# Attention's filler work in pieces, finer waits at the merge, and another order of the last layer's norms, in a two-layer mixer

## The diff under test

1. Fillers of attention are now (kind, index, k0, k1), and a unit can be done in two pieces in two steps. Layer 0's full steps keep chunks 0 to 5, and the steps that had no filler take chunks 6 and 7. The last gate unit begins ahead of the second transposes of the last step. In layer 0's head projections, unit 5 has its first two chunks ahead of the rotation's matmul.
2. The first merge waits for each joined chunk (`cat_ready`) and no longer for all eight.
3. The merge signals after each branch. VectorE multiplies two branches and adds them before it waits for the third.
4. Norms of 256 tokens (the last layer's second, and the final one): the last chunk's squares are not added into ssq by VectorE but summed by TensorE with a second accumulating matmul. The mean is taken after chunk 3 and spread after chunk 5 in the last layer's second norm; a square root of one element is computed earlier on ScalarE.
5. In norms 4 and 5 (the last layer's mixer and second norm) the scaled chunks lie wholly or for two of three in PSUM banks, and are made two ahead.

```diff
-        nk0, nk1, nq0, nq1, nv0, nv1 = (("head", FILL0 + i) for i in range(6))
-        g0, g1, g2 = (("gate", j) for j in range(3))
+        def unit_of(kind, at):
+            return lambda k0, k1: (kind, at, k0, k1)
+        def vt(c):
+            return "vt", c, 0, DC
+        nk0, nk1, nq0, nq1, nv0, nv1 = (unit_of("head", FILL0 + i) for i in range(6))
+        g0, g1, g2 = (unit_of("gate", j) for j in range(3))
         if l == DEPTH - 1:
-            return [([nk0], [nk1]), ([nq0], [nq1]), ([nv0], [("vt", 1)]), ([nv1], [("vt", 2)]), ([g0], []), ([g1], []), ([g2], [])]
-        return [([nk0], [nk1]), ([], []), ([nq0], []), ([], []), ([nq1], []), ([], []),
-                ([nv0], [("vt", 1)]), ([nv1], [("vt", 2)]), ([g0], []), ([], []), ([g1], []), ([], []), ([g2], [])]
+            return [([], [nk0(0, 8)], [nk1(0, 8)]), ([], [nq0(0, 8)], [nq1(0, 8)]), ([], [nv0(0, 8)], [vt(1)]), ([], [nv1(0, 8)], [vt(2)]),
+                    ([], [g0(0, 8)], []), ([], [g1(0, 8)], []), ([g2(0, 4)], [g2(4, 8)], [])]
+        return [([], [nk0(0, 8)], [nk1(0, 6)]), ([], [nk1(6, 8)], []), ([], [nq0(0, 6)], []), ([], [nq0(6, 8)], []),
+                ([], [nq1(0, 6)], []), ([], [nq1(6, 8)], []), ([], [nv0(0, 8)], [vt(1)]), ([], [nv1(0, 8)], [vt(2)]),
+                ([], [g0(0, 6)], []), ([], [g0(6, 8)], []), ([], [g1(0, 6)], []), ([], [g1(6, 8)], []), ([g2(0, 2)], [g2(2, 8)], [])]
+    def bank7_units(l):
+        return [(kind, at) for step in between(l) for part in step for kind, at, k0, k1 in part if k0 == 0]
     def fillers(l):
-        return [u for a, b in between(l) for u in a + b if u[0] in ("head", "gate")]
+        return [u for u in bank7_units(l) if u[0] in ("head", "gate")]
...
         cols = slice(SEQ * v, SEQ * v + SEQ)
-        return bank[:, START_BANKS[d][v], cols] if k == 0 and d < len(START_BANKS) else tmp[:, d % 3, cols]
+        if k == 0 and d < len(START_BANKS):
+            return bank[:, START_BANKS[d][v], cols]
+        if k == 4 and d % 3 < 2:
+            return bank[:, (4, 7)[d % 3], cols]
+        if k == 5:
+            return bank[:, (4, 6, 7)[d % 3], cols]
+        return tmp[:, d % 3, cols]
...
-    MEAN_AT = {2 * TOK: 1, TOK + SEQ: 2, 2 * SEQ: 1}
-    SPREAD_AT = {2 * TOK: 3, TOK + SEQ: 4, 2 * SEQ: 4}
+    def sums_before(k):
+        return DC * (k - 1) - max(k - 5, 0)
+    def last_direct(k, m):
+        return norm_tokens(k) == SEQ and isinstance(m, int) and m == DC - 1
+    MEAN_AT = {2 * TOK: 1, TOK + SEQ: 2, 2 * SEQ: 3}
+    SPREAD_AT = {2 * TOK: 3, TOK + SEQ: 4, 2 * SEQ: 5}
...
-        def square_at(M, Q, par, m, n):
+        def square_at(M, k, par, m, n):
             act.wait_ge(S("x_done"), M + 1)
-            wait(act, S("ssq_added"), Q - 1)
+            wait(act, S("ssq_added"), sums_before(k) + m - 1)
             act.activation(sq[:, par, 0:n], x[:, bass.ds(m, 1), 0:n].rearrange("p a n -> p (a n)"), ACT.Square).then_inc(S("sq_ready"), 1)
...
             last.then_inc(S("first_hi_done"), 1)
+        def load_root():
+            act.activation(rsum[:, 0, 0:1], eps_col[:, 0:1], ACT.Sqrt)
...
+                if half == 1 and nxt == 6:
+                    load_root()
                 ahead = 2 if half == 1 and n == SEQ else 1
...
                         if half == 1:
-                            square_at(m0 + c + i * 2, DC * (nxt - 1) + c + i * 2, c, c + i * 2, norm_tokens(nxt))
+                            square_at(m0 + c + i * 2, nxt, c, c + i * 2, norm_tokens(nxt))
                             if nxt < 6:
...
-                kind, at = u
+                kind, at, _, k1 = u
+                if k1 < DC:
+                    return
                 if kind == "head":
...
-            for p, (before, after) in enumerate(between(l)):
+            for p, (middle, before, after) in enumerate(between(l)):
                 for up in (0, 1):
...
             hi(ph, 0, 1)
+            if norm_tokens(k) == SEQ:
+                load_root()
             for m in range(DC):
                 hi(p_, q % 2, q // 2)
-                square_at(out_step(l, 0) + m, DC * (k - 1) + m, m % 2, m, norm_tokens(k))
-                first_scaled(k, m)
+                if last_direct(k, m):
+                    first_scaled(k, m)
+                    square_at(out_step(l, 0) + m, k, m % 2, m, norm_tokens(k))
+                else:
+                    square_at(out_step(l, 0) + m, k, m % 2, m, norm_tokens(k))
+                    first_scaled(k, m)
             norm(k, following(key))
...
-        def add_squares(Q, par, n):
-            dve.wait_ge(S("sq_ready"), Q + 1)
-            wait(dve, S("ssq_added"), Q)
+        def add_squares(k, m, par, n):
+            if last_direct(k, m):
+                return
+            dve.wait_ge(S("sq_ready"), DC * (k - 1) + m + 1)
+            wait(dve, S("ssq_added"), sums_before(k) + m)
             dve.tensor_tensor(ssq[:, 0:n], ssq[:, 0:n], sq[:, par, 0:n], ALU.add).then_inc(S("ssq_added"), 1)
...
             scaled(0)
+            done = 1
             for d in range(DC):
                 q = DC * k + d
-                if d + 1 < DC:
-                    scaled(d + 1)
+                ahead = 2 if k >= 4 and d else 1
+                while done < min(DC, d + ahead + 1):
+                    scaled(done)
+                    done += 1
                 dve.wait_ge(S("u_hi_done"), q + 1)
...
                         if half == 1:
-                            add_squares(DC * (nxt - 1) + c + i * 2, c, norm_tokens(nxt))
+                            add_squares(nxt, c + i * 2, c, norm_tokens(nxt))
                             if nxt < 6:
...
             NP = len(js) // 2
-            for p, (before, after) in enumerate(between(l)):
+            for p in range(NP + 1):
                 for up in (0, 1):
...
             def body(i):
-                dve.wait_ge(S("sig_ready"), 3 * MG0 + 3 + i * 3)
+                def gated(j):
+                    dve.wait_ge(S("sig_ready"), 3 * MG0 + j + 1 + i * 3)
+                    gates = first_sig(j, n) if isinstance(i, int) and i == 0 else sig[:, j, 0:n]
+                    return dve.tensor_tensor(tmp[:, j, 0:n], bank[:, 3 + j, 0:n], gates, ALU.mult)
+                for j in range(2):
+                    dve.wait_ge(S("branch_done"), 2 * MG0 + j + 1 + i * 2)
+                    last = gated(j)
+                last.then_inc(S("two_gated"), 1)
+                dve.wait_ge(S("two_gated"), MG0 + 1 + i)
+                dve.tensor_tensor(tmp[:, 3, 0:n], tmp[:, 0, 0:n], tmp[:, 1, 0:n], ALU.add).then_inc(S("sum_step"), 1)
                 dve.wait_ge(S("w_used"), finished(phases[key], 3, 0, i, 1))
-                for j in range(3):
-                    gates = first_sig(j, n) if isinstance(i, int) and i == 0 else sig[:, j, 0:n]
-                    last = dve.tensor_tensor(tmp[:, j, 0:n], bank[:, 3 + j, 0:n], gates, ALU.mult)
-                last.then_inc(S("prod_done"), 1)
+                gated(2).then_inc(S("prod_done"), 1)
                 dve.wait_ge(S("prod_done"), MG0 + 1 + i)
-                dve.tensor_tensor(tmp[:, 3, 0:n], tmp[:, 0, 0:n], tmp[:, 1, 0:n], ALU.add).then_inc(S("sum_step"), 1)
                 dve.wait_ge(S("sum_step"), 2 * MG0 + 1 + i * 2)
...
                 update(finished(phases[l, "wo"], m % 2, m // 2), wo_bank(m), m, k, late_tokens(l))
-                add_squares(DC * k + m, m % 2, norm_tokens(k + 1))
+                add_squares(k + 1, m, m % 2, norm_tokens(k + 1))
                 first_split(k + 1, m)
...
+        def token_sums(k):
+            direct = last_direct(k, DC - 1)
+            pe.wait_ge(S("ssq_added"), sums_before(k + 1))
+            for a in range(norm_tokens(k) // P):
+                last = pe.matmul(bank[:, 4, a:a + 1], ssq[:, P * a:P * a + P], ones_mean[:, 0:1], start=True, stop=not direct)
+                if direct:
+                    if a == 0:
+                        pe.wait_ge(S("sq_ready"), DC * k)
+                    last = pe.matmul(bank[:, 4, a:a + 1], sq[:, 1, P * a:P * a + P], ones_mean[:, 0:1], start=False, stop=True)
+            return last
         def mean_square(k):
-            pe.wait_ge(S("ssq_added"), DC * k)
-            for a in range(norm_tokens(k) // P):
-                last = pe.matmul(bank[:, 4, a:a + 1], ssq[:, P * a:P * a + P], ones_mean[:, 0:1], start=True, stop=True)
-            last.then_inc(S("ms_ready"), 1)
+            token_sums(k).then_inc(S("ms_ready"), 1)
...
-            def unit_part(idx, at, part):
-                n = head_tokens(l, HEAD[idx][0])
-                slot, g, _ = ph.at(idx, 0)
-                pe.wait_ge(S("w_lo_ready"), 2 * g + 1 + part)
-                for kk in range(LO_SPLIT * part, LO_SPLIT * part + LO_SPLIT):
+            def part_of(ph, j, per, n, at, k0, k1):
+                slot, g, _ = ph.at(j, 0, 0, per)
+                for kk in range(k0, k1):
+                    if kk in (k0, LO_SPLIT):
+                        pe.wait_ge(S("w_lo_ready"), 2 * g + (2 if kk >= LO_SPLIT else 1))
```

(39 more changed lines are left out.)

## The program it belongs to

```python
for l in range(2):
    x = x + 0.5*mx[2]*swiglu(modulate(rms_norm(x, norm_ffn1[l]), mx[0], mx[1]), ffn1_w_in[l], ffn1_w_out[l])
    h = ...                                   # the same for the context, with mh
    ux, uh = modulate(rms_norm(x, norm_mix[l]), mx[3], mx[4]), ...
    yx, yh = token_mixer(ux, uh, ...)         # below
    x = x + mx[5]*yx
    x = x + 0.5*mx[8]*swiglu(modulate(rms_norm(x, norm_ffn2[l]), mx[6], mx[7]), ffn2_w_in[l], ffn2_w_out[l])
return rms_norm(x, final_norm)

def token_mixer(...):
    f, gq, gk, gv, nq, nk, nv, gate = split(u @ w_in)   # 1792 + 3*1024 columns
    y_f = fourier_mix(f) @ w_fourier                    # 256 channels  -> 1024
    y_g = gqa(rope(rms(gq)), rope(rms(gk)), gv) @ w_gqa_out   # 512 channels
    y_n = neighbourhood_attention(nq, nk, nv, ...) @ w_na_out # 256 channels
    return (sig(gate_f)*y_f + sig(gate_g)*y_g + sig(gate_n)*y_n) @ w_o
```

## Baseline

| | |
|---|---|
| median of 3 runs | 2008.56 us (2006.93 to 2010.17) |
| profiled execution's own time | 2008.89 us |
| its span in the profile | 2007.1 us |
| granted TensorE clock, mean | 0.997 of full speed |
| PE busy | 1960.2 us (98%) |
| PEld busy | 1585.7 us (79%) |
| DVE busy | 812.1 us (40%) |
| ACT busy | 656.4 us (33%) |
| POOL busy | 1007.0 us (50%) |
| chain that ended last | PE 92%, DVE 5%, issue 1%, ACT 1% |

### Profiler output for the unedited kernel

How to read it: one execution, slowest core, us unless ns; L and a number is a source line. 1 busy time by engine, 2 the same in 40 slices (tenths; PEclk the granted TensorE clock), 3 DMA queues, 4 the chain that set the end, 5 groups by cost and what they waited for, 6 DMA issues and landing times.

```text
span 2007.1 us, 28479 instructions
## 1 busy us (share of the span) xinstructions
PE 1960.2 (98%) x10115; PEld 1585.7 (79%) x10115; DVE 812.1 (40%) x1336; ACT 656.4 (33%) x1035; POOL 1007.0 (50%) x835
## 2 busy tenths in 40 slices
PE   7999999999999999999999999999999899999998
PEld 4777777787667888878877887787778777997887
DVE  4222122367762214623122354221224765466455
ACT  4212112243443223412211243122113444444434
POOL 2544444443113445445544445454445532987997
PEclk9999999999999999999999999999999999999999
DMA  9654654342112323553354236524523521655664
GB/s 335 221 171 164 218 184 157 114 139 83 43 43 74 102 86 105 167 180 114 117 167 131 72 113 213 172 87 147 171 82 93 155 74 54 184 172 151 186 187 137
DMA packets 413705, 279.28 MB, mean 139 GB/s; under 512 B 25474, under 2 KB 398716, under 8 KB 406188
## 3 DMA queue, kind: packets, MB, share of 16 engines
q1 hardware_dynamic: 401996, 206.79, 34.7%
q10 hardware_dynamic: 11520, 71.05, 9.5%
q0 software_dynamic: 96, 0.16, 0.0%
HBM read 276.92 MB, written 1.05 MB: 138 GB/s over the span
## 4 chain that ended last, share of the span: by engine, by line
PE 92%; DVE 5%; issue 1%; ACT 1%; DMA 0%; POOL 0%; SPq 0%; DVEq 0%; ACTq 0%
PE bank L1497 25%; PE bank L1498 25%; PE bank L1499 25%; PE bank L1506 4%; PE bank L1618 3%; PE bank L1505 3%; PE bank L1921 1%; PE bank L1874 1%; PE bank L1939 1%; DVE tmp L1020 1%; PE bank L1504 1%; DVE u_lo L1026 1%; DMA tok_rows<-in_ctx 0%; PE bank L1793 0%; PE bank L1605 0%
## 5 line engine op out<-in xcount | busy, mean ns | idle before, releaser
L551 POOL TENSOR_TENSOR w_lo<-w_raw,w_hi 128x512 fp32r<-128x512 f32 (+2 forms) x816 | 993.8, 1247 | 954.8 <-ACT w_hi L587 954.3
L1497 PE MATMUL bank<-u_hi,w_hi 128*128 128x512 f32 (+1 forms) x1704 | 634.6, 372 | 6.9 <-DVE u_lo L1026 5.1
L1499 PE MATMUL bank<-u_hi,w_lo 128*128 128x512 f32 (+1 forms) x1704 | 626.2, 368 | 0.0
L1498 PE MATMUL bank<-u_lo,w_hi 128*128 128x512 f32 (+1 forms) x1672 | 617.9, 370 | 0.0
L587 ACT ACTIVATE w_hi<-w_raw 128x1024 fp32r<-128x1024 f32 (+2 forms) x408 | 382.8, 969 | 187.7 <-PE bank L1499 160.2
L1497 PEld LDWEIGHTS bank<-u_hi,w_hi 128*128 128x128 f32 x1704 | 321.6, 189 | 86.4 <-DVE hf L1163 21.0
L1499 PEld LDWEIGHTS bank<-u_hi,w_lo 128*128 128x128 f32 x1704 | 321.5, 189 | 53.7
L1498 PEld LDWEIGHTS bank<-u_lo,w_hi 128*128 128x128 f32 x1672 | 315.6, 189 | 51.3 <-issue 0.2
L1163 DVE TENSOR_TENSOR hf<-bank,sg 128x512 f32<-128x512 f32 (+1 forms) x85 | 53.2, 626 | 537.0 <-ACT sg L709 534.7
L709 ACT ACTIVATE sg<-bank 128x512 f32<-128x512 f32 (+1 forms) x85 | 46.4, 545 | 637.9 <-PE bank L1499 573.4
L1497 PE MATMUL bank<-h_hi,w_hi 128*128 128x512 f32 (+1 forms) x539 | 209.3, 388 | 0.0
(11 more groups left out here) (210 smaller groups left out, 2006.0 us busy)
## 6 DMA issues: line engine op xcount, KB each, us to landing
w_raw<-in_ffn_w_in SPq DMA_DIRECT2D x172, 512.0 KB, 3.7
mod_w<-in_mod_w ACTq DMA_DIRECT2D x56, 1024.0 KB, 6.9
w_raw<-in_w_in SPq DMA_DIRECT2D x68, 512.0 KB, 3.6
w_raw<-in_ffn_w_out SPq DMA_DIRECT2D x64, 384.0 KB, 2.9
w_raw<-in_ffn_w_out SPq DMA_DIRECT2D x64, 320.0 KB, 2.8
mod_first<-in_mod_w SPq DMA_DIRECT2D x8, 1024.0 KB, 11.7
mod_w<-in_mod_w ACTq DMA_DIRECT2D x16, 512.0 KB, 5.1
w_raw<-in_w_o SPq DMA_DIRECT2D x16, 512.0 KB, 3.3
```

The lines of the kernel that those rows point to most:

```text
L551: pool.tensor_tensor(w_lo[:, slot, k0:k1, :], w_raw[:, slot, k0:k1, :], w_hi[:, slot, k0:k1, :].bitcast(F32), ALU.subtract).then_inc(S("w_ ...
L1497: pe.matmul(dst, w_hi[:, slot, kk, :], hi_, start=start, stop=False)
L1498: pe.matmul(dst, w_hi[:, slot, kk, :], lo_, start=False, stop=False)
L1499: return pe.matmul(dst, w_lo[:, slot, kk, :], hi_, start=False, stop=stop)
```

## Timing with the edit

Change in run time: -0.61%.

The kernel took 1997.14 us (1995.92 to 1998.33, 5 runs) against 2008.67 us before; the ratio is 0.9939, with a 95% interval of 0.9925 to 0.9952. It is faster, by 11.5 us. The profiled execution took 1996.06 us; its span is 12.8 us shorter than that of before.

The account below looks back on a forecast made before the run. Bound by TensorE or the chain feeding it, so only idle gaps can be won: 4 + 3 + 2.9 + 1.5 + 0.7 + 2.5 + 1 + 0.4 = 16 us, taken as 13 us. Forecast 1995.5 us, range 1990 to 2003.

Parts of the forecast that it names:

- TensorE is bound by itself, and only idle gaps can be won: Whole kernel: TensorE is busy 98% of the span, so only its waits, about 43 us, can be won back.
- Fillers: Attention and head projections: quarter units win 4 us, the split last gate unit 3 us, the early part before a rotation 0.7 us.
- The unit split around a rotation: Layer 0's head projections: the early part of a unit ahead of a rotation gives 0.7 us.
- The split last gate unit: Second transposes of both layers' last attention steps: it stands in front and takes 3 of their 3.7 us of waits.
- the quarter units: Layer 0's attention, empty steps: six matmuls ahead of the products with the values cover five waits of 4.4 us; counted 4 us.
- the quarters come out of steps that do not wait there: Layer 0's attention: the full steps giving up quarters have no such wait, so 4 of 4.4 us count as gain.
- Waits per joined chunk: First merges: waiting for joined chunks one by one lets 21 matmuls cover the last subtraction, 2.9 us.
- Branch sums: End of the last merge: a product and an addition fewer, so its 1.5 us wait goes.
- The last layer's norms: Mixer's norm gains 1 us, second norm 2.5 us, from a shorter VectorE chain and remainders falling from 1.50 to 0.40 us.
- The end: End of the kernel: one addition fewer and two small matmuls more, 0.4 us gained.
- The discount from 16 to 13 us: Whole sum: some of the 16 us comes back as short waits behind the moved work, so 13 us is taken.
- The path by which the kernel would have become slower: Full steps: softmax and weight splitting end last, 19 steps lose 1 us each, giving 2014 us; slower had chance 0.03.

## Review

### Why the prediction held, and which of its terms did not

**The outcome.** The kernel got 11.5 us faster (2008.67 to 1997.14 us, ratio 0.9939, 0.9925 to 0.9952), because TensorE, 98% busy, was given work or finer waits in the gaps of its two attentions, its first merges and two norms. Its idle time fell by 10.9 us in the profiles. Putting the parts back one at a time, with half-speed stretches of the clock taken out, priced them: the fillers in pieces, with the head-projection unit split around a rotation, 5.9 us, the waits per joined chunk 3.05 us, the last layer's norms 1.56 + 1.15 - 0.5 = 2.2 us, the branch sums 0.1 us. That is 11.3 us of the 12.8 us between the two profiled spans, and 9.0 us of it are the fillers and the waits per joined chunk, gaps in and around attention. Most of the rest is the clock: 1.2 GHz stretches of 3.4 us, two in the profile before (the granted clock in them 0.51 and 0.50) and one after.

**TensorE is bound by itself, and only idle gaps can be won: right.** Stages that the change left alone kept their length to 0.1 us over 800 us. The forecast put all of TensorE's waiting at about 43 us; the profile has 46.9 us idle (2007.1 less 1960.2), which changes no term.

**Fillers, 4 + 3 + 0.7 us forecast, 5.9 us measured: too much.** The unit split around a rotation gave 1.1 us for the 0.7 forecast. The split last gate unit was to take 3 of the 3.7 us of three waits ahead of second transposes, but only two of these stood in last steps, 2.0 us in layer 1 and 0.6 us in layer 0; it took 1.4 and 0.6 us of them, 2.0 us. The rest is the quarter units, forecast at 4 us for the five waits of 4.4 us ahead of the products with values. These waits did go, but layer 0's attention won only 2.8 us beside the 0.6 us of its gate unit. The step that failed was "the quarters come out of steps that do not wait there". A quarter unit of 1.36 us taken out of a full step brings TensorE that much sooner to the next step's second transposes, whose bank the copy of the first probabilities has to free. VectorE copies only when it has joined the finished chunk (cat_hi and cat_lo, 1.4 us). The waits ahead of these transposes grew from 0.12 us to 1.5 us in the two neighbourhood pairs; with one of 0.7 us in an earlier step, which had been 1.1 us, they are 3.6 us over layer 0. With the joining moved behind the copy of the probabilities they were gone, and layer 0's attention was 2.5 us shorter (94.7 for 97.2 us; the kernel took 1995.0 us). With the neighbourhood pairs' two split units made whole again it was 0.8 us shorter than in the changed kernel (one profile): there the split loses 0.4 us a pair.

**Waits per joined chunk, 2.9 us forecast, 3.05 us measured: right.** With one wait for all eight chunks, TensorE waited for cat_lo 2.9 us again. The last chunk is needed by the last three of 24 matmuls, and the others cover its 1.4 us.

**Branch sums, 1.5 us forecast, 0.1 us measured: mis-sized.** The wait for mg_lo fell from 1.5 to 0.2 us, and the next wait, for VectorE's update of x that frees the bank, grew from 1.3 to 2.4 us. VectorE came 1.25 us earlier to two additions of 128x8, which then took 1.44 us instead of 0.35 us, until GpSimd's weight remainders ended. With the sums put back behind the third branch the additions took 0.36 us again, and the kernel 1997.2 us, the same. The Trainium skill, page "SBUF — State Buffer", section "Who interferes with whom", says that a VectorE instruction with two SBUF inputs contends with a GpSimd instruction that reads SBUF, and that one with at most one SBUF input, outside the two-port modes, does not. The traces agree: the additions, with both inputs in SBUF, took 0.35 us with GpSimd idle and 1.44 us with it at work.

**The last layer's norms, 1 + 2.5 us forecast, 1.56 + 1.15 us measured.** That remainders get fast with one operand in PSUM was right. The last two of the second norm took 2.63 us from tmp in SBUF, and the last three take 1.26 us from PSUM, both with GpSimd at work. In the mixer's norm the first two took 2.01 us from tmp and take 0.88 us from PSUM, and the last wait for GpSimd's weight remainder fell from 1.0 to 0.4 us. Its waits for u_lo did mostly stay: they were 4.4 us (the forecast named 5.1 us, of which 0.7 us stands at the start of the kernel) and are 4.1 us. What the chunks in PSUM and making them two ahead are each worth was not measured apart. In the second norm VectorE's part from the spread to the column sums fell from 9.2 to 7.2 us (1810.7 to 1819.9, and 1799.7 to 1806.9). What the forecast left out was ScalarE, which now ends last: a rounding of weights until 1807.43 and the load of silu's table, 1.28 us, before the first silu at 1808.74, for which VectorE's input had been ready since 1807.4. Of the 2.0 us that VectorE won, 1.3 us went into this; the wait for hf grew from 1.8 to 2.4 us. The Trainium skill, page "ScalarE: Activation LUTs", section "What ACT_TABLE_LOAD costs", gives about 1283 ns for the load, which agrees with the 1.28 us here, and 1380 ns more for a drain; no such gap shows in these traces, where the function follows 0.01 us behind the load.

**The end, 0.4 us gained forecast, 0.5 us lost.** The addition that was taken out did pay: from the last product's end to TensorE's sums of squares it was 2.17 us before and is 1.75 us now, which is the 16 transposes of the output without a wait. But the two matmuls added for the last squares were not small. In the profile the sums went from four matmuls in 0.35 us to eight in 0.80 us, so that from the last product to ScalarE's root it was 2.55 us before and 2.57 us after. The 0.5 us were lost ahead of the last product. The square root computed early, meant to save a table load that was hidden beside TensorE's work at the end, puts that 1.28 us in front of the last products' weight roundings, and the first matmul that needs their remainders starts 0.62 us behind the one before it, instead of 0.23 us with the last layer's norms as before; ten matmuls on it is 0.5 us. The kernel with the norms as before differs in more than the early root, so that the root alone costs this is read from the traces and was not measured on its own.

**The discount from 16 to 13 us.** "Some will come back as short waits behind the moved work" is what happened, three times, with sizes of 1.4, 1.1 and 1.3 us. But the 3 us were worked out from no row, and the parts came to 11.3 us, 4.7 us under the sum of 16. That the time fell inside the range owes something to the discount and to errors of both signs, and not to the size of each term. The path by which the kernel would have become slower, finer pieces making softmax end last in every full step, showed only in the two neighbourhood pairs, at 0.4 us each and not 1 us, and there VectorE's joining ended last and not softmax.

### What to carry to other kernels

A gap of the bound engine that is filled with work taken from elsewhere moves the engine to its next wait earlier by the piece's length. So price a filler by the wait that stands behind the place it was taken from, and look at what the other engine does just ahead of the signal: here the order of two jobs on VectorE was worth 2.5 us over three waits, nearly what the pieces in that stage had won (2.8 us). Where engines differ by a microsecond or less, a shortened chain wins only up to the next engine that ends last, so follow it to the instruction that frees the bank before counting its length as gain. And compare stages by their length, with the clock's stretches marked: timed runs that scatter by 2 us could not have told the branch sums' 0.1 us from the 1.5 us forecast.

### What the runs showed of the hardware that was not expected

TensorE at half clock costs little where VectorE sets the pace. A half-speed stretch twice as long, in the kernel with one wait for all joined chunks, lay in the mixer's norm of layer 1 (us, busy by engine, PEclk, DMA, GB/s):

```profile
1575.20:1582.00 6.80, 5.96 (x25) 5.20 (x24) 6.66 (x19) 4.96 (x9) 0.94 (x1) 0.50 0.01 2
```

The stage grew by 0.33 us (19.17 for 18.84 us), and by 0.12 and 0.15 us in two other kernels with such a stretch there, while a stretch of 3.4 us in the products behind the second norm cost 1.6 us (63.9 for 62.3 us). The length of a wait did not tell whether a stretch followed: after 2.4 us for x the clock fell in the changed kernel, and after 2.4 us for hf it did not.
